# Two transformer blocks on one core: other slots for the softmax weights, the mask and the sums of stick-breaking attention

### What is the reference?

```python
# first block: band softmax
s = einsum('bqhd,bkhd->bhqk', qc, kb) * scale + bias
pr = softmax(where(valid, s, neg))
y = einsum('bhqk,bkhd->bqhd', pr, vb)

# second block: window softmax with a sink logit
s = where(valid, q @ k * scale - slope * dist, -inf)
p = softmax(concatenate([s, sink]))[..., :-1];  o = p @ v

# second block: stick-breaking
z = q @ k * scale;  causal = kpos < tpos
log_fail = where(causal, log_sigmoid(-z), 0.0)
suffix = cumsum(log_fail, reverse=True) - log_fail
a = where(causal, exp(log_sigmoid(z) + suffix), 0.0);  o = a @ v
```

### What was edited?

The transposing of the softmax weights moves from s+4 to s+3, the product with the values from s+6 to s+4. In stick-breaking the triangular sums move to s+3, the product with the values to s+4, so that it stands behind the logits of the next pair. The mask is written ahead of the logits instead of being added behind them. Both heads of a pair are handled in the same slot. Two starting slots of the band attention move by two (68 and 72 become 70 and 74), and ScalarE does the high part of the result ahead of the exponentials. The core of the diff:

```diff
-BAND_SLOTS = (51, 55, 59, 63, 68, 72, 83, 87)
+BAND_SLOTS = (51, 55, 59, 63, 70, 74, 83, 87)
-TURN_IN, SECOND, WEIGHTS, WEIGH = -2, 1, 4, 6
+TURN_IN, WEIGHTS, WEIGH = -2, 3, 4
+TRIANGLE, STICK_WEIGH = 3, 4
 # TensorE, logits of stick-breaking
+                for h in range(2):
+                    pe.matmul(tp[:, banks(p)[h], 0:T], ident_r[:], mask_r[:].rearrange("p b q -> p (b q)"), start=True,
+                              stop=False, skip_group_check=True)
                 for a, b, c in ((0, P, P), (P, T, 0)):
                     for h in (2 * p, 2 * p + 1):
                         z = tp[:, banks(p)[h % 2], c:c + T - a]
-                        pe.matmul(z, KT3[half(h), p, a:b], QT3[half(h), p, a:T], start=(a == 0), stop=False,
-                                  skip_group_check=True)
-                for h in range(2):
-                    pe.matmul(tp[:, banks(p)[h], 0:T], ident_r[:], mask_r[:].rearrange("p b q -> p (b q)"), start=False,
-                              stop=True, skip_group_check=True).then_inc(z_full, 1)
+                        mm = pe.matmul(z, KT3[half(h), p, a:b], QT3[half(h), p, a:T], start=False, stop=True,
+                                       skip_group_check=True)
+                        if a:
+                            mm.then_inc(z_full, 1)
-                p = pair_at(STICK_SLOTS, s - WEIGHTS)
+                p = pair_at(STICK_SLOTS, s - TRIANGLE)
                 if p is not None:
                     arguments(p)
...
-                p = pair_at(STICK_SLOTS, s - WEIGH)
+                p = pair_at(STICK_SLOTS, s - STICK_WEIGH)
 # ScalarE, band attention (window attention alike)
-                for late in range(2):
-                    p = pair_at(BAND_SLOTS, s - SECOND - late)
-                    if p is not None:
-                        exps(2 * p + late, 2 * p + late, SB, PB, nmax, rsum)
                 p = pair_at(BAND_SLOTS, s - WEIGH)
                 if p is not None:
                     out_hi(ZH, p, p, p)
+                p = pair_at(BAND_SLOTS, s)
+                if p is not None:
+                    for h in (2 * p, 2 * p + 1):
+                        exps(h, h, SB, PB, nmax, rsum)
 # VectorE, stick-breaking
-                for late in range(2):
-                    p = pair_at(STICK_SLOTS, s - late)
-                    if p is not None:
-                        softplus_argument(2 * p + late)
+                p = pair_at(STICK_SLOTS, s)
+                if p is not None:
+                    for h in (2 * p, 2 * p + 1):
+                        softplus_argument(h)
                 lo(C_IN2, [8 * S_TILE + 4 + s])
-                for late in range(2):
-                    p = pair_at(STICK_SLOTS, s - 1 - late)
-                    if p is not None:
-                        h = 2 * p + late
+                p = pair_at(STICK_SLOTS, s - 1)
+                if p is not None:
+                    for h in (2 * p, 2 * p + 1):
                         dve.wait_ge(ln_done, h + 1)
                         dve.tensor_tensor(SE[:, h % 4, :], SE[:, h % 4, :], SM[:, h % 4, :], ALU.add).then_inc(sp_done, 1)
-                for late in range(2):
-                    p = pair_at(STICK_SLOTS, s - 2 - late)
-                    if p is not None:
-                        h = 2 * p + late
+                    for h in (2 * p, 2 * p + 1):
                         dve.wait_ge(sp_high, h + 1)
                         dve.tensor_tensor(SEL[:, h % 4, :], SE[:, h % 4, :], SEH[:, h % 4, :].bitcast(F32),
                                           ALU.subtract).then_inc(sp_split, 1)
```

More of the change, by code:

```diff
@@ L1466, in _ @@
                     copy_weights(p, PAIRS + p, PT2)
-                for late in range(2):
-                    p = pair_at(WINDOW_SLOTS, s - SECOND - late)
-                    if p is not None:
-                        h = 2 * p + late
-                        exps(HEADS + h, h, SB2, PB2, nmax2, rsum2, 1)
                 p = pair_at(WINDOW_SLOTS, s - WEIGH)
@@ L1474, in _ @@
                     out_hi(AH, p, p, PAIRS + p)
+                p = pair_at(WINDOW_SLOTS, s)
+                if p is not None:
+                    for h in (2 * p, 2 * p + 1):
+                        exps(HEADS + h, h, SB2, PB2, nmax2, rsum2, 1)
                 q = s - STICK_TURN
@@ L1490, in gates @@
                 last.then_inc(acc_free[a], 1)
-                if 8 * n + 9 < STICK_SLOTS[-1] + WEIGHTS:
+                if 8 * n + 9 < STICK_SLOTS[-1] + TRIANGLE:
                     act.preload_act_table_set("natural_log_exp_and_others")
@@ L1507, in _ @@
                         act.activation(SA[:, h % 2, :], tp[:, banks(p)[h % 2], 0:3 * P], ACT.Exp).then_inc(a_done, 1)
-                for late in range(2):
-                    p = pair_at(STICK_SLOTS, s - late)
-                    if p is not None:
-                        h = 2 * p + late
+                p = pair_at(STICK_SLOTS, s - STICK_WEIGH)
+                if p is not None:
+                    out_hi(AH, PAIRS + p, p, 2 * PAIRS + p)
+                p = pair_at(STICK_SLOTS, s)
+                if p is not None:
+                    for h in (2 * p, 2 * p + 1):
                         act.wait_ge(z_read, h + 1)
@@ L1515, in _ @@
                         act.activation(SE[:, h % 4, :], SE[:, h % 4, :], ACT.Ln, bias=1.0).then_inc(ln_done, 1)
-                    p = pair_at(STICK_SLOTS, s - 2 - late)
-                    if p is not None:
-                        h = 2 * p + late
+                p = pair_at(STICK_SLOTS, s - 1)
+                if p is not None:
+                    for h in (2 * p, 2 * p + 1):
                         act.wait_ge(sp_done, h + 1)
                         act.activation(SEH[:, h % 4, :], SE[:, h % 4, :], ACT.Copy).then_inc(sp_high, 1)
-                p = pair_at(STICK_SLOTS, s - WEIGH)
-                if p is not None:
-                    out_hi(AH, PAIRS + p, p, 2 * PAIRS + p)
                 if s % 8 == 1 and s > 8:
@@ L1818, in band_slot @@
                     copy_pair(QT1, KT1, p, p, banks(p)[1])
-                for late in range(2):
[L1820 to L1828, removed]
+                p = pair_at(BAND_SLOTS, s)
+                if p is not None:
+                    if p == 0:
+                        dve.wait_ge(bias_masked, 1)
+                    for h in (2 * p, 2 * p + 1):
+                        maxima(h)
+                p = pair_at(BAND_SLOTS, s - 1)
+                if p is not None:
+                    for h in (2 * p, 2 * p + 1):
+                        normalise(h, h, PB, rsum, rrec)
                 lo(C_IN1, [s + 4])
@@ L2010, in _ @@
                     copy_window(s)
[L2011 to L2018, removed]
+                p = pair_at(WINDOW_SLOTS, s)
+                if p is not None:
+                    for h in (2 * p, 2 * p + 1):
+                        window_maxima(h)
+                p = pair_at(WINDOW_SLOTS, s - 1)
+                if p is not None:
+                    for h in (2 * p, 2 * p + 1):
                         normalise(HEADS + h, h, PB2, rsum2, rrec2, 1)
```

### Where does the old version spend its time?

The page is one execution under the profiler, slowest core; times in us unless marked ns, Lnnn a source line. Parts: engine busy times, 40 slices in busy tenths (PEclk is TensorE's granted clock), DMA queues, the critical chain, the costliest instruction groups (busy, mean ns, idle before and its releaser), DMA issues.

```text
span 2599.5 us, 35910 instructions
## 1 busy us (share of the span) xinstructions
PE 2589.3 (100%) x12518; PEld 2151.6 (83%) x12518; DVE 1514.3 (58%) x1864; ACT 1306.6 (50%) x1720; POOL 83.6 (3%) x96
## 2 busy tenths in 40 slices
PE   9999999999999999999999999999999999999998
PEld 7877788888888888888887888888888888888887
DVE  5657556777777754455667665465545454544444
ACT  5455445555555543355645466434544444454443
POOL 2000000111110100000000000000000000000000
PEclk9999999999999999999999999999999999999999
DMA  7655555666666565565665555655566666666564
GB/s 232 218 151 150 167 186 174 195 188 189 188 188 190 186 198 194 194 200 189 180 177 154 162 149 157 194 189 187 172 201 187 192 186 189 190 187 208 194 193 156
DMA packets 301381, 479.63 MB, mean 185 GB/s; under 512 B 15474, under 2 KB 124132, under 8 KB 301024
## 3 DMA queue, kind: packets, MB, share of 16 engines
q1 hardware_dynamic: 299328, 471.67, 59.2%
q0 software_dynamic: 1808, 6.33, 0.7%
q10 hardware_dynamic: 144, 0.26, 0.0%
HBM read 476.10 MB, written 2.10 MB: 184 GB/s over the span
## 4 chain that ended last, share of the span: by engine, by line
PE 99%; ACT 0%; DMA 0%; DVE 0%; issue 0%; ACTq 0%; DVEq 0%
PE acc L590 25%; PE acc L591 25%; PE acc L592 25%; PE acc L892 12%; PE acc L885 6%; PE tp L618 1%; PE tp L681 1%; PE tp L663 1%; PE tp L673 0%; PE tp L730 0%; PE tp L1082 0%; PE tp L1021 0%; PE tp L1008 0%; PE tp L826 0%; PE tp L744 0%; PE acc L1118 0%
## 5 line engine op out<-in xcount | busy, mean ns | idle before, releaser
L1590 DVE TENSOR_TENSOR WL<-WR,WH 128x1024 fp32r<-128x1024 f32 x891 | 1104.5, 1240 | 979.9 <-ACT WH L1137 977.4
L1137 ACT ACTIVATE WH<-WR 128x1024 fp32r<-128x1024 f32 x891 | 943.7, 1060 | 1199.4 <-PE acc L592 1023.8
L590 PE MATMUL acc<-WH,A 128*128 128x512 f32 x1328 | 524.8, 395 | 0.5 <-DVE WL L1590 0.5
L592 PE MATMUL acc<-WH,A 128*128 128x512 f32 x1328 | 517.8, 390 | 0.0
L591 PE MATMUL acc<-WL,A 128*128 128x512 f32 x1328 | 517.4, 390 | 0.0
L892 PE MATMUL acc<-A,WH 128*128 128x512 f32 x1408 | 336.4, 391 | 0.0
L892 PEld LDWEIGHTS acc<-A,WH 128*128 128x128 f32 x1408 | 258.6, 188 | 50.0
L590 PEld LDWEIGHTS acc<-WH,A 128*128 128x128 f32 x1328 | 249.7, 188 | 57.5 <-issue 7.6
L592 PEld LDWEIGHTS acc<-WH,A 128*128 128x128 f32 x1328 | 249.4, 188 | 53.0
L591 PEld LDWEIGHTS acc<-WL,A 128*128 128x128 f32 x1328 | 249.7, 188 | 49.9 <-issue 0.2
L590 PE MATMUL acc<-WH,BH 128*128 128x512 f32 x688 | 268.2, 390 | 0.0
(11 more groups left out here) (311 smaller groups left out, 1981.6 us busy)
## 6 DMA issues: line engine op xcount, KB each, us to landing
WR<-in_w_in_dram SPq DMA_DIRECT2D x199, 512.0 KB, 3.7
WR<-in_w_ffn_up_dram SPq DMA_DIRECT2D x176, 512.0 KB, 3.7
WR<-in_w_ffn_down_dram SPq DMA_DIRECT2D x176, 512.0 KB, 4.2
WR<-in_w_ffn_in_dram SPq DMA_DIRECT2D x176, 512.0 KB, 3.9
WR<-in_w_out_dram SPq DMA_DIRECT2D x64, 512.0 KB, 3.7
WR<-in_w_in_dram SPq DMA_DIRECT2D x65, 256.0 KB, 3.0
WR<-in_w_ple_gate_dram SPq DMA_DIRECT2D x32, 512.0 KB, 4.3
WR<-in_w_branch_a_dram SPq DMA_DIRECT2D x16, 512.0 KB, 4.2
```

Source lines behind the costliest of these rows:

```text
L590: pe.matmul(o, H[:, kt + k, cols], WH[:, s, k], start=begin, stop=False)
L592: mm = pe.matmul(o, L[:, kt + k, cols], WH[:, s, k], start=False, stop=end)
L1137: act.activation(WH[:, n % RING], WR[:, n % RING], ACT.Copy).then_inc(hi_done, 1)
L1590: dve.tensor_tensor(WL[:, n % RING], WR[:, n % RING], WH[:, n % RING].bitcast(F32), ALU.subtract).then_inc(lo_done, 1)
```

### What were the times without the change?

| what | value |
|---|---|
| profiled execution, own time | 2601.26 us |
| its span | 2599.5 us |
| TensorE busy | 2589.3 us, 100% of the span |
| TensorE weight load busy | 2151.6 us, 83% |
| VectorE busy | 1514.3 us, 58% |
| ScalarE busy | 1306.6 us, 50% |
| share of TensorE in the chain that ended last | 99% |
| granted TensorE clock | 1.0 over the whole span |
| rounding a chunk (L1137, ScalarE) | 891 times, mean 1060 ns |
| remainder of a chunk (L1590, VectorE) | 891 times, mean 1240 ns |
| two sigmoids of a gate tile (L1488) in the stick-breaking stage | mean 685 ns each; 1283 ns for each of two table loads beside them |

### Did it help?

About level: a run takes 0.16% less time than it did.

The changed kernel takes 2597.09 us (median of 22 runs, 2596.45 to 2597.78) beside 2601.18 us before (22 runs, 2600.62 to 2602.25). That is 4.1 us less; the ratio is 0.9984 with a 95% interval of 0.9978 to 0.9990. The slowest run after is faster than the fastest run before. The forecast was 2599.8 us, 1.4 us down, as a change within 0.2%. The time did stay within 0.2%, but it lies inside the range of 2597 to 2604 by only 0.09 us, and the step down is about three times the forecast one.

The account below looks back on a forecast made before the run. The prediction took TensorE's own work to bound the kernel: 2.4 us less for fewer shape changes, 0.8 us back for a third interruption, about -1.6 us in sum. It forecast 2599.8 us, range 2597 to 2604.

Parts of the forecast that it names:

- TensorE bounds the kernel, and nothing that the other engines do sooner shortens it: Attention stages: TensorE waits on no score, weight or sum, so earlier VectorE or ScalarE work cannot shorten the end.
- Each pair saves one change of shape at 0.1 us (three in place of four): Weighing directly behind the next pair's scores: three changes between 128-row and 64-wide matmuls instead of four, about 0.1 us each.
- 24 pairs gain: All three attentions: every one of 24 pairs saves one change, 24 x 0.1 = 2.4 us less.
- The third place of interruption in the band attention costs 8 x 0.1 us: First attention: each period gets a third interruption, 8 x 0.1 us, which takes back 0.8 us.
- The tighter deadlines are met, narrowly: Stick-breaking sums: the chain of both heads takes about 8.2 us and fits narrowly into 9.1 us.
- The way to a slower kernel: Stick-breaking: gate sigmoids delay the sums, TensorE waits 1 us in all 8 pairs, 2609 us; slower by over 0.2%: 0.08.

### Why was the prediction right in its direction and too small?

**The main cause.** The kernel became 4.1 us faster (2601.18 to 2597.09 us) because in 19 places TensorE now goes from the scores or logits of one pair (64 rows of the array) straight to the weighing of another, the product with the values (64 columns of it), and no longer returns between the two to matmuls that use all 128 rows and columns. With the weighing alone moved back to a place of its own the kernel took 2601.80 us: all of the gain is this neighbourhood. With the order of mask and logits alone turned back, which puts two full-shape matmuls between logits and weighing in seven places, it took 2598.60 us, 1.5 us more; and with a full-shape matmul added in front of every weighing it took 3.4 us longer than with the same matmul added in front of the scores (2605.99 and 2602.56 us). That matmul is plain float32 like the pieces around it, so it is the shape that costs and not the type.

The Trainium skill names a mechanism in "TensorEngine Tiling (Array Packing)", section "Key Properties": a change of the tiling mode, as opposed to another tile of the same mode, drains TensorE. The traces agree that the change has a price, with 0.32 us into the 64-row or 64-wide matmuls and 0.34 us behind them where full-shape matmuls follow each other every 0.23 us. That these pieces are such modes, and that the added time is a drain, no run here shows.

**TensorE bounds the kernel, and nothing that the other engines do sooner shortens it: right.** TensorE waited neither before nor after on anything in the attentions. The kernel with the weighing put back keeps the earlier turning and sums and every reordering on VectorE and ScalarE, and is no faster than the original (2601.80 and 2601.18 us).

**Each pair saves one change of shape at 0.1 us (three in place of four): the term that was mis-sized.** The two steps were read rightly, 0.32 in place of 0.23 us on the way in and 0.34 on the way out. But the direct step from scores to weighing was counted as a third change at the same price, and in the trace it costs no more than the step from scores back to the chunks (the next piece starts 0.85 and 0.86 us behind them). So leaving out the return to full shape spares both a longer step out and a longer step in, about 0.2 us together, and the matmuls behind a change also follow each other a little more slowly for a while (up to 0.24 us). Measured: 0.30 us per period in the window attention (13.73 to 13.43 us), 0.20 us at a place for the mask and 0.20 us for the added matmul. So it is 0.2 to 0.3 us, two to three times the estimate.

**24 pairs gain: too many.** A weighing finds scores in its slot (the place behind one chunk) only where the next pair starts four slots later: five times in the band attention, seven each in the two others, 19 in all.

**The third place of interruption in the band attention costs 8 x 0.1 us: wrong.** An interruption by full-shape matmuls costs hardly more than the matmuls themselves: in the window attention the six transposes of the weights add 0.67 us to the chunks in a place of their own and add 0.67 us ahead of the scores (1.74 us with them, 1.07 without; each time from the last chunk matmul ahead of the place to the fifth behind it, less five plain steps of 0.2275 us). With the weighing put back, which gives most periods one or two places more than they have in the original kernel, seven periods of the window attention took 95.95 us (96.09 before), of the band attention 120.53 us (120.28) and of stick-breaking 101.31 us (100.85): at most 0.07 us a period. The band attention gained 1.00 us in the trace where the forecast has 8 x 0.1 - 0.8 = 0.

By the traces, from one chunk matmul ahead of each attention to the same one behind it, the sum is 4.2 us (1.00 + 1.94 + 1.25), beside 4.1 us measured; the forecast's -1.6 us was 24 x 0.1 less 0.8. The saving at a place was put too low and the third place too high, and the count of 24 only made up for a part of it. The sum gives 2599.55 us (2601.15 - 1.6), and 2599.8 was forecast. That the time still lies in the range, by 0.09 us, is luck.

**The tighter deadlines are met, narrowly: right.** The chain to the stick-breaking sums was put at 8.2 of 9.1 us, 0.9 us of room; in the trace 0.60 to 0.78 us are left in all 8 pairs, those behind the sigmoids with their table loads among them. The way to a slower kernel, waits of 1 us in every pair, did not come about. Its 2609 us is 8 us more than the time before; on top of the forecast sum it would have been 2607.6 us.

Left open: how the 0.2 to 0.3 us divide between the way in, the way out and the slower matmuls behind; what TensorE does in them; and whether the weighing ahead of the scores would do as well as behind them, which wasn't tried.

### What carries over to other kernels?

TensorE waited for nothing in these attentions, and its time still depended on the order of its matmuls: put those that use less than the whole array next to each other, and keep full-shape ones (a mask, say) out from between them. Look for the price in the starts of successive matmuls, not in the list of waits, and price an order by whole periods from one piece to the same piece of the next pair, since the first lengthened gap shows only a part of it and can stand without a loss: behind the six full-shape transposes alone the first chunk matmul also holds its successor for 0.31 us (1403.41 to 1403.72 us in the changed kernel), but it starts 0.03 us behind the last transpose, where the transposes follow each other every 0.11 us. Moving work of full shape to an interruption of its own cost at most 0.07 us here, so it can be used to clear such a neighbourhood.

### What was not expected of the hardware?

- A direct step from 64-row to 64-wide matmuls, itself a change of shape, costs no more than the step from 64-row ones back to full shape: the weighing starts 0.85 us behind the scores (1392.89 to 1393.74 us), and so does a chunk matmul (0.86 us, 1381.63 to 1382.49 us).
- A small plain float32 matmul (128 by 128 by 128) shows as two in the trace and costs 0.23 us, while a float32r matmul of the same size in the stick-breaking sums is followed by the next 0.06 us later (1522.04 to 1522.10 us).
